# Issuing the 512 KB transfers of a hybrid decoder layer as pairs of 120 and 8 rows

### Which function is being tuned?

```
def _layer(x, ...):                      # D_MODEL 1024, D_FF 4096, 8 heads of 64
    h = _rmsnorm(x, norm1_g)
    proj = h @ w_in                      # 512 pooling columns, 1792 RWKV columns
    pool_out, new_pool = _pool_mixer(proj[..., :POOL_W], ...)
    rwkv_out, new_S, new_shift = _rwkv7_mixer(proj[..., POOL_W:], ...)
    x = x + concatenate([pool_out, rwkv_out], axis=-1) @ w_out
    h2 = _rmsnorm(x, norm2_g)
    x = x + square(relu(h2 @ w_up)) @ w_down
    return x, new_S, new_shift, new_pool
y = _rmsnorm(x, norm_f_g)
```

### What was edited?

The transfers of 128 rows of 4 KB listed below are each issued as two: rows 0 to 119, then rows 120 to 127, both adding to the same semaphore. The waits ask for twice the count, so a waiter sees the tile when both have landed. This holds for `xin`, `xo` from x, the store of `xo`, `X1` and all MLP weights (16 each of the first four, 64 of the last). The stores of y, the loads of w_out and w_in, the constants and the transfers of the decode tokens stay as they were.

```
     def __init__(self, es, nc, name, parts=1):
+        self.sem, self.parts = es.enter_context(nc.semaphore(name)), parts
     def at(self, n):
-        return self.sem, 16 * n
+        return self.sem, 16 * self.parts * n
...
-        d_xin = [landed(f"d_xin{i}") for i in range(2)]; d_xo = [landed(f"d_xo{i}") for i in range(2)]; d_xs1 = [landed(f"d_xs1{i}") for i in range(2)]
+        d_xin = [landed(f"d_xin{i}", 2) for i in range(2)]; d_xo = [landed(f"d_xo{i}", 2) for i in range(2)]; d_xs1 = [landed(f"d_xs1{i}", 2) for i in range(2)]
...
+            def by_rows(landed_, out, src):
+                for r in (slice(0, 120), slice(120, 128)):
+                    sp.dma_start(out=out[r, :], in_=src[r, :]).then_inc(landed_.sem, 16)
...
-                sp.dma_start(out=xin[ti][:, :], in_=x_d[ti * 128:(ti + 1) * 128, :]).then_inc(d_xin[ti].sem, 16)
+                by_rows(d_xin[ti], xin[ti], x_d[ti * 128:(ti + 1) * 128, :])
...
             def first_weights(k):
-                sp.dma_start(out=stgm[0][:, :], in_=src).then_inc(d_w0.sem, 16)
+                by_rows(d_w0, stgm[0], src)
...
-                    sp.dma_start(out=x1_d[i * 128:(i + 1) * 128, :], in_=xo[i % 2][:, :]).then_inc(d_xs1[i % 2].sem, 16)
+                    by_rows(d_xs1[i % 2], x1_d[i * 128:(i + 1) * 128, :], xo[i % 2])
...
-                        sp.dma_start(out=xo[i % 2][:, :], in_=x_d[(i + 2) * 128:(i + 3) * 128, :]).then_inc(d_xo[i % 2].sem, 16)
+                        by_rows(d_xo[i % 2], xo[i % 2], x_d[(i + 2) * 128:(i + 3) * 128, :])
...
-                    sp.dma_start(out=X1[i][:, :], in_=x1_d[i * 128:(i + 1) * 128, :]).then_inc(d_x1[i].sem, 16)
+                    by_rows(d_x1[i], X1[i], x1_d[i * 128:(i + 1) * 128, :])
...
-                        sp.dma_start(out=stgm[k % 2][:, :], in_=w_up_d[...]).then_inc(d_wm[k % 2].sem, 16)
+                        by_rows(d_wm[k % 2], stgm[k % 2], w_up_d[k * 128:(k + 1) * 128, fb * FB:(fb + 1) * FB])
```

More of the change, by code:

```diff
@@ L63, with __init__ @@
 class Landed:
-    def __init__(self, es, nc, name):
-        self.sem = es.enter_context(nc.semaphore(name))
+    def __init__(self, es, nc, name, parts=1):
+        self.sem, self.parts = es.enter_context(nc.semaphore(name)), parts
     def at(self, n):
-        return self.sem, 16 * n
+        return self.sem, 16 * self.parts * n
 class Banks:
@@ L211, in build_program @@
         steps = lambda name, names: Steps(es, nc, name, names)
-        landed = lambda name: Landed(es, nc, name)
+        landed = lambda name, parts=1: Landed(es, nc, name, parts)
         X1s = M.alloc("X1s", [128, D], F32)
@@ L366, in build_program @@
         d_stg = [landed(f"d_stg{i}") for i in range(3)]; d_stp = [landed(f"d_stp{i}") for i in range(3)]
-        d_xin = [landed(f"d_xin{i}") for i in range(2)]; d_xo = [landed(f"d_xo{i}") for i in range(2)]; d_xs1 = [landed(f"d_xs1{i}") for i in range(2)]
-        d_x1 = [landed(f"d_x1{i}") for i in range(NTILE)]; d_wo = [landed(f"d_wo{i}") for i in range(2)]
+        d_xin = [landed(f"d_xin{i}", 2) for i in range(2)]; d_xo = [landed(f"d_xo{i}", 2) for i in range(2)]; d_xs1 = [landed(f"d_xs1{i}", 2) for i in range(2)]
+        d_x1 = [landed(f"d_x1{i}", 2) for i in range(NTILE)]; d_wo = [landed(f"d_wo{i}") for i in range(2)]
         d_spr = landed("d_spr"); d_spl = landed("d_spl"); d_bhr = landed("d_bhr"); d_shs = landed("d_shs"); d_pls = landed("d_pls"); d_sga = landed("d_sga")
@@ L371, in build_program @@
         d_pout = landed("d_pout"); d_shp = landed("d_shp"); d_wkvp = landed("d_wkvp"); d_gf = landed("d_gf")
-        d_w0 = landed("d_w0"); d_wm = [landed(f"d_wm{i}") for i in range(2)]; d_y = landed("d_y")
+        d_w0 = landed("d_w0", 2); d_wm = [landed(f"d_wm{i}", 2) for i in range(2)]; d_y = landed("d_y")
         DVE_LOAD = steps("dve_load", [f"pd{i}" for i in range(3)])
@@ L647, in sync_program @@
                     else:
-                        sp.dma_start(out=xo[i % 2][:, :], in_=x_d[(i - 6) * 128:(i - 5) * 128, :]).then_inc(d_xo[i % 2].sem, 16)
+                        by_rows(d_xo[i % 2], xo[i % 2], x_d[(i - 6) * 128:(i - 5) * 128, :])
                 elif kind == "s_tok" and i == 4:
@@ L680, in sync_program @@
                     sp.wait_ge(*ACT_NORM.at(i, "hn"))
-                    sp.dma_start(out=xin[i % 2][:, :], in_=x_d[(i + 2) * 128:(i + 3) * 128, :]).then_inc(d_xin[i % 2].sem, 16)
+                    by_rows(d_xin[i % 2], xin[i % 2], x_d[(i + 2) * 128:(i + 3) * 128, :])
                 elif kind == "u" and i == NTILE - 1:
@@ L732, in sync_program @@
                     if k < 8:
-                        sp.dma_start(out=stgm[k % 2][:, :], in_=w_up_d[k * 128:(k + 1) * 128, fb * FB:(fb + 1) * FB]).then_inc(d_wm[k % 2].sem, 16)
+                        by_rows(d_wm[k % 2], stgm[k % 2], w_up_d[k * 128:(k + 1) * 128, fb * FB:(fb + 1) * FB])
                     else:
                         r0 = fb * FB + (k - 8) * 128
-                        sp.dma_start(out=stgm[k % 2][:, :], in_=w_dn_d[r0:r0 + 128, :]).then_inc(d_wm[k % 2].sem, 16)
+                        by_rows(d_wm[k % 2], stgm[k % 2], w_dn_d[r0:r0 + 128, :])
                 elif kind == "y":
```

### Where does the old version spend its time?

The page is one execution under the profiler, slowest core; times in us unless marked ns, Lnnn a source line. Parts: engine busy times, 40 slices in busy tenths (PEclk is TensorE's granted clock), DMA queues, the critical chain, the costliest instruction groups (busy, mean ns, idle before and its releaser), DMA issues.

```text
span 996.8 us, 28729 instructions; the slowest of 8 cores (988.5 to 996.8 us)
## 1 busy us (share of the span) xinstructions
PE 908.6 (91%) x11747; PEld 534.6 (54%) x11824; DVE 634.5 (64%) x1306; ACT 542.9 (54%) x1102; POOL 179.4 (18%) x247
## 2 busy tenths in 40 slices
PE   1689898989999899998799999999999999999997
PEld 1446666566766666666564545444444445545443
DVE  2975999789989999889764454334324343333457
ACT  2668979678898878886566222311231111242345
POOL 0221535335253534233010000000000000000000
PEclk9869999999999999999999999999999999999999
DMA  9844132221133212024644852223133111110115
GB/s 256 251 158 115 50 108 66 66 90 41 42 111 108 66 45 87 6 76 135 222 153 155 254 193 67 85 64 106 56 95 104 48 38 46 62 43 1 64 66 210
DMA packets 38315, 99.94 MB, mean 100 GB/s; under 512 B 5372, under 2 KB 15514, under 8 KB 38170
## 3 DMA queue, kind: packets, MB, share of 16 engines
q1 hardware_dynamic: 38186, 98.11, 31.1%
HBM read 78.71 MB, written 19.85 MB: 99 GB/s over the span
## 4 chain that ended last, share of the span: by engine, by line
PE 64%; DVE 12%; issue 8%; ACT 8%; DMA 7%; SPq 1%; POOL 0%; DVEq 0%; ACTq 0%; POOLq 0%
PE ps L1095 21%; PE ps L1075 20%; PE ps L876 6%; PE ps L1056 3%; DMA stgm<-w_down 2%; PE ps L833 2%; DVE QB L1244 1%; DMA stgp<-g_lora_up 1%; PE ps L787 1%; PE ps L969 1%; PE ps L950 1%; PE ps L957 1%; DVE UB L1239 1%; DMA X<-x 1%; ACT L1485 1%
## 5 line engine op out<-in xcount | busy, mean ns | idle before, releaser
L1095 PE MATMUL ps<-WDN,actT 128*128 128x512 bf16 x998 | 225.2, 379 | 3.4 <-ACT WDN L1430 1.9
L1075 PE MATMUL ps<-H2T,WUP 128*128 128x512 bf16 x1001 | 226.5, 379 | 1.6 <-issue 0.5
L1532 ACT ACTIVATE rl<-ps 128x512 bf16<-128x512 f32 x128 | 74.8, 595 | 279.3 <-PE ps L1075 188.5
L1095 PEld LDWEIGHTS ps<-WDN,actT 128*128 128x128 bf16 x1024 | 99.7, 98 | 121.6 <-issue 2.4
L1075 PEld LDWEIGHTS ps<-H2T,WUP 128*128 128x128 bf16 x1024 | 99.3, 98 | 117.8 <-issue 0.3
L1299 DVE TENSOR_TENSOR actT<-rl 128x512 bf16<-128x512 bf16 x128 | 53.1, 426 | 169.7 <-PE ps L1095 107.9
L1313 DVE SCALAR_TENSOR_TENSOR X<-ps,rs,X 128x512 f32<-128x512 f32 x128 | 92.5, 747 | 84.7 <-PE ps L1095 84.7
L876 PE MATMUL ps<-hT,WIN 128*128 128x257 bf16 x896 | 122.4, 288 | 21.0 <-DVE hT L1152 9.3
L876 PEld LDWEIGHTS ps<-hT,WIN 128*128 128x128 bf16 x896 | 86.9, 102 | 44.1 <-issue 10.1
L1462 ACT ACTIVATE TMP<-ps,pder 128x256 f32<-128x256 f32 x112 | 52.8, 476 | 41.9 <-PE ps L876 41.2
L1244 DVE TENSOR_TENSOR QB<-ps,QB 128x512 bf16<-128x512 f32 x80 | 54.6, 683 | 13.5 <-PE ps L969 13.1
(11 more groups left out here) (261 smaller groups left out, 1626.0 us busy)
## 6 DMA issues: line engine op xcount, KB each, us to landing
stgm<-w_up SPq DMA_DIRECT2D x32, 512.0 KB, 4.0
stgm<-w_down SPq DMA_DIRECT2D x32, 512.0 KB, 4.1
stgw<-w_in SPq DMA_DIRECT2D x9, 1024.0 KB, 11.7
xin<-x SPq DMA_DIRECT2D x16, 512.0 KB, 5.7
xo<-x SPq DMA_DIRECT2D x16, 512.0 KB, 4.0
x<-xo SPq DMA_DIRECT2D x16, 512.0 KB, 5.0
X<-x SPq DMA_DIRECT2D x16, 512.0 KB, 5.7
y<-X SPq DMA_DIRECT2D x16, 512.0 KB, 2.7
```

Source lines behind the costliest of these rows:

```text
L1075: o = pe.matmul(pb[:, :], lhsT=WUP[fb % 2][:, c, fc * 128:(fc + 1) * 128], rhs=H2T[g][:, c, :], start=(c == 0), stop=(c == 7))
L1095: o = pe.matmul(pb[:, :], lhsT=actT[:, fc, k * 128:(k + 1) * 128], rhs=WDN[fb % 2][:, fc, dh * 512:(dh + 1) * 512], start=(fc == 0), stop= ...
L1532: act.activation(out=rl[o % 2][:, :], in_=PS[B.bank(p)][:, :], func=AF.Relu)._wait_ge(*PE_UP.at(o, "p")).then_inc(ACT_UP.sem, 1)
```

### What were the times without the change?

| | |
|---|---|
| time, median of 3 runs | 996.77 us (995.5 to 998.25) |
| the profiled execution's own time | 998.36 us |
| its span on the slowest core, and the range of the 8 cores | 996.8 us; 988.5 to 996.8 us |
| busy, share of the span: TensorE, VectorE, ScalarE, GpSimd | 91%, 64%, 54%, 18% |
| TensorE busy from 650 to 980 us (MLP) | 328.17 of 330 us |
| TensorE busy from 0 to 25 us | 4.44 of 25 us |
| DMA share: 0 to 25, 500 to 525, 650 to 980 us | 0.90, 0.51, 0.20 |
| 512 KB transfers, median from issue to landing | w_up 4.0, w_down 4.1, `xin` 5.7, `xo` 4.0, store of `xo` 5.0, `X1` 5.7, y 2.7 us |
| w_in blocks (1024 KB), median from issue to landing | 11.7 us |

### What was predicted before the run?

The prediction took the serial staging chain of the first weight block, where TensorE has no slack, as the bound: 10 x 0.35 = 3.5 us plus 0.5 us at the start, 4.0 us slower, so 1000.8 us, range 996.8 to 1008.0.

### What happened to the run time?

The edit cost 2.0% of the run time.

The kernel became slower: 1017.99 us, median of 5 runs (1015.28 to 1019.77), against 996.77 us. The ratio is 1.0205, with a 95% interval of 1.018 to 1.0229, some 20.5 us. The profiled execution took 1015.28 us; its spans are 1004.1 to 1013.7 us on the eight cores, mean 1009.3, against a mean of 993.2 before.

A forecast was written before the change was run, and what follows sets the result against it.

The forecast's parts named there:

- Where the change acts: First weight block, staged through one buffer: from 510.8 to 563 us TensorE has no slack and waits for what the chain gains.
- The start: Kernel start: two more issues push constants and w_in back by up to 0.9 us, about half counting; 0.5 us in the sum.
- The cost of a second transfer: Each chain link: second issue 0.33 us plus a short gap, about 0.38 us, partly hidden under the large part; estimated 0.35 us.
- the prediction's sum of 4.0 us: Whole kernel: 3.5 us from the first weight block's chain plus 0.5 us at the start, 4.0 us slower.
- The number of links: Chain from 510.8 to 563 us: six or seven w_down loads, xo store, xo and X loads; about ten links, 3.5 us.
- counter-case: Small part wholly hidden, other cores with more slack: time stays about 997.5 us; chance of within 0.3%: 0.35.
- The case called well above the sum: 120 rows spread worse over the 16 DMA engines than 128: 1 us a link, 1008 us; no chance of its own given.

### Why the prediction had the direction and the place, and a fifth of the size

The main cause of the slowdown, 996.8 to 1018.0 us (ratio 1.0205), is that a load of 120 rows takes longer than one of 128, and not that a second transfer is issued. With 15 of the 16 pieces of the first weight block loaded as 120 rows each, their last 8 rows left out and nothing issued behind them, such a load took 4.89 us against 4.19 us before, and the kernel 1006.2 us (ratio 1.009). And with the same 128 transfers split in other ways the cost follows the row counts of the parts: by columns, so that both parts keep 128 rows, 0.51% (0.24 to 0.79); into 112 and 16 rows 1.17% (0.91 to 1.44); into 120 and 8 rows 2.05% (1.8 to 2.29). The three intervals do not touch. By the differences of these ratios, each uncertain by some 3 to 4 us, about 5 of some 20.5 us come with any second transfer, 6 to 7 more with parts of other than 128 rows, and 9 more with the particular counts 120 and 8, which run on 15 and on 8 engines, as the completion packets count (896 = 128 x 7 more than before).

The times from the first issue of a piece to its last landing, in the first weight block: medians of the w_down pieces that the chains of waits name, and means of the second to the sixteenth piece on all eight cores.

| kernel | ratio | median, chains, us | mean, all, us |
|---|---|---|---|
| before | 1 | 4.07 | 4.19 |
| 120 + 8 rows everywhere (the change) | 1.0205 | 4.77 | 5.11 |
| 112 + 16 rows everywhere | 1.0117 | 4.62 | 4.84 |
| two halves by columns everywhere | 1.0051 | 4.46 | 4.55 |
| 120 + 8 rows in the first weight block alone | 1.0121 | 4.76 | 5.10 |
| 120 + 8 rows in all but the first weight block | 1.0152 | 4.47 | 4.59 |
| 120 rows in one transfer, the rest left out | 1.009 | 4.69 | 4.89 |
| 112 rows in one transfer, the rest left out | 1.0 | 4.39 | 4.39 |

Point by point:

- **Where the change acts: right.** The prediction said that the MLP hides later weights and that the first weight block, staged piece by piece through one buffer, has no slack. From 650 to 980 us TensorE stayed busy for 329.4 of 330 us on one core (330.0 before). Of the 16.1 us by which the mean core's span grew, 14.0 arise between 456 and 600 us, where TensorE was busy 131.7 us before and 122.7 us after on the mean core, at a granted clock of 0.97 and then 0.94. With only the 16 pieces of that block split the kernel took 1009.2 us (ratio 1.0121).
- **The start: not seen.** It was given 0.5 us. TensorE was busy for 3.8 us of the first 25 on the mean core before and 3.7 after. The first issue of the staging, at 450 us, came 0.8 us later; but in the three kernels that are the same as the one before up to that issue it came 1.4 to 2.4 us earlier, so 0.8 us is within the scatter.
- **The cost of a second transfer, 0.35 us a link: about right, where both parts keep 128 rows.** By columns a piece landed 0.36 us later on the mean (0.39 by the medians), and the kernel lost 0.5%, where the prediction's sum of 4.0 us is 0.4%. That the sums agree too is in part luck, as the number of links was not right (below).
- **The step that failed: a transfer of 120 rows was taken to be as fast as one of 128.** The sum held the second issue only; a worse spread of 120 rows stood beside it as a case, at 1 us a link, and was not priced in. With 120 rows in one transfer a piece landed 0.70 us later than a whole one (4.89 against 4.19), and with the 8 rows issued behind them, again in the first block alone, 0.91 later (5.10): the second transfer adds 0.2 us, and the rest of its time hides behind the 120 rows. The term for a link was 0.35 us and is 0.92 in the changed kernel (0.70 by the medians of the w_down pieces).
- **The number of links: too small.** The prediction counted ten, from the chain of the slowest core from 510.8 us on, which holds nine: six w_down loads, of 3.9 us on the mean and not 4.2, a store and two loads. The first eight pieces, w_up, were left out of the count. But VectorE's waits for them grew from 2.5 to 9.5 us: the way to the ninth piece grew from 48.9 to 54.2 us, the rest of the staging from 50.5 to 57.8 us, together 12.6 us or 0.8 us for each of 16 pieces.
- **Not in the sum: what split transfers do to their neighbours.** With the staging whole again and all else split the kernel still took 1012.0 us (ratio 1.0152), and whole pieces landed 0.40 us later (4.59 against 4.19). In the changed kernel the DMA engines were busier from 456 to 600 us, 0.65 against 0.59, and moved 166 instead of 188 GB/s. Each half of the change makes the stage late by itself (1.2% and 1.5%), and together they are less than their sum.

The prediction's counter-case, a small part wholly hidden and the time unchanged, had most of the hiding right (0.2 us of the part was left to see) and missed because what it hides behind had become slower. The case called well above the sum, 1008 us at 1 us a link, named the slower 120 rows, priced a link about right and multiplied it by too few links.

What stays open is why such a transfer is slow. 112 rows in one transfer, on all 16 engines, landed after 4.39 us on the mean, with seven eighths of the bytes of a whole one that takes 4.19, and left the time unchanged (ratio 1.0, 0.9982 to 1.0019); 120 rows, on 15 engines with 8 rows each, landed after 4.89 us. So neither the engine count nor the rows on the busiest engine (8 with 120 rows as with 128) explains it alone. The packets themselves take longer: from 456 to 600 us one of 4 KB took 202 ns on the mean before, 208 with the 112-row loads, 220 with the 120-row loads and 251 in the changed kernel. The Trainium skill (SBUF — State Buffer, section "Door 1: The DMA port swizzle") ties the rate of a DMA to how many on-chip memory ports its partitions reach, and (DMA: Bandwidth & Descriptors, section "The descriptor swizzle") gives each engine one port of its own in a transfer of 128 partitions. Engines that meet at a port in other shapes would fit packets that take longer. No run here shows a port, so that is not shown.

### What carries over to other kernels?

Keep transfers at the full 128 rows, and if one must be split, try first a split in which each part keeps them: here columns cost a quarter of what rows 120 and 8 did. Before pricing a split, work out on how many engines each part will run, and check the small packets of the profile for it; a part that leaves the row count of 128 needs a measured price, not that of the whole. When links of a serial chain grow, count the links that have little slack today too, and look at what else is on the queues in that stage.

### What did the runs show of the hardware that was not expected?

- A load of 120 rows of 4 KB took longer than one of 128: 4.89 against 4.19 us on the mean in the same place. 112 rows took 4.39 us.
- Two transfers of 128 rows and 512 columns, 256 KB each, landed only 0.36 us later on the mean than one of 512 KB, though with 128 more packets.
- A transfer's shape slows others: whole 512 KB loads went from 4.19 to 4.59 us on the mean when only their neighbours were split, and over the whole kernel the same bytes held the DMA engines for 5628 instead of 4960 us (slowest cores; 4 KB packets of 238 instead of 200 ns).
